# Full-array forms for the small TensorE steps, and attention masks taken from TensorE to VectorE

## What was changed

- The score masks are no longer matmuls. The table that held 0 and -30000 now holds 3e38 and 0, and VectorE takes the minimum of the 128 exponentials and the table, in place, after ScalarE has written them (352 instructions). The values of a masked step wait for it.
- LAG goes from 3 to 4.
- Small TensorE steps take the whole array of 128 by 128, with zeros in the unused rows or columns: score matmuls (96 rows before), the second compression matmul (two of 64 by 32 become one), the transpose of compressed keys, compressed scores and values, the transpose of the selection, the bias of the gating unit. Of q and k, pairs of heads are transposed together: 96 transposes in place of 192. The two copies out of PSUM that took two heads each become two instructions each.
- Tiles grow to fit, are zeroed once at the start, and `kcmpT` is cleared when a new layer begins (not all shown).

```diff
@@ -92,7 +92,7 @@
-    c["c_tri"] = np.stack([np.where(n[:, None] > n[None, :], NEG, 0.0), np.where(n[:, None] <= n[None, :], NEG, 0.0)], axis=1).reshape(128, 256).astype(np.float32)
+    c["c_tri"] = np.stack([np.where(n[:, None] > n[None, :], 0.0, 3e38), np.where(n[:, None] <= n[None, :], 0.0, 3e38)], axis=1).reshape(128, 256).astype(np.float32)
...
@@ -125,7 +125,7 @@
-LAG = 3
+LAG = 4
...
@@ -815,7 +821,7 @@
-                        pt = PT[0:32 * g + 32, k, :]
+                        pt = PT[:, k, :]
...
@@ -934,8 +940,7 @@
-                        for a in range(2):
-                            t = T.transpose(psb[0:64, b0 + 1 + k, a * 512 + i * 128:a * 512 + (i + 1) * 128], qr[:, i, 128 * k + 64 * a:128 * k + 64 * a + 64], identb[:])
+                        t = T.transpose(psb[:, b0 + 1 + k, i * 128:(i + 1) * 128], qr[:, i, 128 * k:128 * k + 128], identb[:])
...
@@ -970,30 +975,25 @@
-                r0 = 32 * g
-                for a in range(2):
-                    half = slice(64 * a, 64 * a + 64)
-                    t = T.matmul(ps[r0:r0 + 32, 3 - a, 0:64], lhsT=hid[half, :], rhs=w2kv[half, l, :], start=True, stop=True)
-                t.then_inc(*pe_cmp.inc(u, "w2"))
+                T.matmul(ps[:, 3, 0:128], lhsT=hid[:], rhs=w2kv[:, l, :], start=True, stop=True).then_inc(*pe_cmp.inc(u, "w2"))
...
-                T.transpose(psb[0:64, 0, 0:32], kcr[r0:r0 + 32, :], identb[r0:r0 + 32, r0:r0 + 32]).then_inc(*pe_cmp.inc(u, "kT"))
-
-                nk = 32 * g + 32
+                T.transpose(psb[:, 0, 0:128], kcr[:], identb[:]).then_inc(*pe_cmp.inc(u, "kT"))
+
...
-                    T.matmul(ps[0:nk, h, :], lhsT=kcmpT[:, 0:nk], rhs=qx[0:64, h, :], start=True, stop=True).then_inc(*pe_cq.inc(u, h))
+                    T.matmul(ps[:, h, :], lhsT=kcmpT[:], rhs=qx[:, h, :], start=True, stop=True).then_inc(*pe_cq.inc(u, h))
...
-                        t = T.matmul(ps[:, h, ti * 97:ti * 97 + cw], lhsT=PT[0:nk, h, ti * 128:(ti + 1) * 128], rhs=vcmp[0:nk, 0:cw], start=True, stop=True)
+                        t = T.matmul(ps[:, h, ti * 97:ti * 97 + cw], lhsT=PT[:, h, ti * 128:(ti + 1) * 128], rhs=vcmp[:, 0:cw], start=True, stop=True)
...
@@ -1018,7 +1018,7 @@
-                        t = T.transpose(psb[64:96, 3, ti * 128:(ti + 1) * 128], selb[:, ti, :], identb[:])
+                        t = T.transpose(psb[:, 3, ti * 128:(ti + 1) * 128], selw[:, 32 * ti:32 * ti + 128], identb[:])
...
@@ -1036,8 +1036,8 @@
-                        bias = sgub4[:, 2 * pr + hh, :].unsqueeze(1).to_broadcast([1, 4, 128])
-                        T.matmul(ps[64 * hh:64 * hh + 64, b0 + 2 + pr, :].rearrange("p (i t) -> p i t", i=4), lhsT=onesb[96:97, :], rhs=bias, start=True, stop=False)
+                        bias = sgub4[:, 2 * pr + hh, :].unsqueeze(1).to_broadcast([128, 4, 128])
+                        T.matmul(ps[64 * hh:64 * hh + 64, b0 + 2 + pr, :].rearrange("p (i t) -> p i t", i=4), lhsT=onesb[:], rhs=bias, start=True, stop=False)
...
@@ -1059,15 +1059,10 @@
-                    diag, edge = masked(steps[n])
...
-                        t = T.matmul(ps[:, n % 2, 0:ncol], lhsT=kwin[0:96, kt * 128:(kt + 1) * 128], rhs=qx[0:96, h, c0:c0 + ncol], start=True, stop=not (diag or edge))
+                        t = T.matmul(ps[:, n % 2, 0:ncol], lhsT=kwin[:, kt * 128:(kt + 1) * 128], rhs=qx[:, h, c0:c0 + ncol], start=True, stop=True)
...
-                        t = T.matmul(ps[:, n % 2, 0:ncol], lhsT=kslc[0:96, kt * 128:(kt + 1) * 128], rhs=qx[0:96, h, c0:c0 + ncol], start=True, stop=not (diag or edge))
-                    if diag:
-                        t = T.matmul(ps[:, n % 2, 0:128], lhsT=identb[:], rhs=tri[:, 0, :], start=False, stop=not edge)
-                    if edge:
-                        t = T.matmul(ps[:, n % 2, ncol - 128:ncol], lhsT=identb[:], rhs=tri[:, 1, :], start=False, stop=True)
+                        t = T.matmul(ps[:, n % 2, 0:ncol], lhsT=kslc[:, kt * 128:(kt + 1) * 128], rhs=qx[:, h, c0:c0 + ncol], start=True, stop=True)
...
@@ -1080,6 +1075,8 @@
+                    if any(masked(steps[n])):
+                        q.wait_ge(*dve_mask.at(N))
...
@@ -1284,7 +1281,9 @@
-                A.copy(qx[0:64, 2:4, :], psb[0:64, b0 + 2, :].rearrange("p (h t) -> p h t", h=2)).then_inc(*act_q.inc(u))
+                for a in range(2):
+                    t = A.copy(qx[0:64, 2 + a, :], psb[64 * a:64 * a + 64, b0 + 2, 0:512])
+                t.then_inc(*act_q.inc(u))
...
@@ -1309,7 +1308,7 @@
-                    t = A.activation(out=hid[half, :], in_=ps[half, 1 + a, 0:32], func=AF.Gelu_apprx_tanh, bias=cbias[half, :])
+                    t = A.activation(out=hid[half, 32 * g:32 * g + 32], in_=ps[half, 1 + a, 0:32], func=AF.Gelu_apprx_tanh, bias=cbias[half, :])
...
@@ -1317,12 +1316,11 @@
-                nk = 32 * g + 32
...
-                    A.activation(out=PT[0:nk, h, :], in_=ps[0:nk, h, :], func=AF.Exp, scale=SCALE).then_inc(*act_pc.inc(u, h))
+                    A.activation(out=PT[:, h, :], in_=ps[:, h, :], func=AF.Exp, scale=SCALE).then_inc(*act_pc.inc(u, h))
...
@@ -1737,10 +1740,11 @@
-                        V.tensor_copy(qx[0:64, 0:2, :], psb[0:64, b0 + 1, :].rearrange("p (h t) -> p h t", h=2)).then_inc(*dve_qk.inc(u, 0))
+                        V.tensor_copy(qx[0:64, 0, :], psb[0:64, b0 + 1, 0:512])
+                        V.tensor_copy(qx[0:64, 1, :], psb[64:128, b0 + 1, 0:512]).then_inc(*dve_qk.inc(u, 0))
...
-                        V.tensor_copy(kwin[0:64, g * 512:(g + 1) * 512], psb[0:64, b0 + 3, 512:1024]).then_inc(*dve_qk.inc(u, 2))
+                        V.tensor_copy(kwin[0:64, g * 512:(g + 1) * 512], psb[64:128, b0 + 3, 0:512]).then_inc(*dve_qk.inc(u, 2))
...
@@ -1758,7 +1762,7 @@
-                step(V.tensor_copy(vcmp[r0:r0 + 32, 0:64], ps[r0:r0 + 32, 2, 0:64]))
+                step(V.tensor_copy(vcmp[r0:r0 + 32, 0:64], ps[r0:r0 + 32, 3, 64:128]))
...
@@ -1770,7 +1774,9 @@
-                V.tensor_copy(kcmpT[:, r0:r0 + 32], psb[0:64, 0, 0:32]).then_inc(*dve_cmp.inc(u, "kT"))
+                if u and g == 0:
+                    V.memset(kcmpT[0:64, 32:128], 0.0)
+                V.tensor_copy(kcmpT[0:64, r0:r0 + 32], psb[0:64, 0, r0:r0 + 32]).then_inc(*dve_cmp.inc(u, "kT"))
...
@@ -1901,6 +1907,16 @@
+                    if 0 < n <= len(STEPS[g]):
+                        diag, edge = masked(STEPS[g][n - 1])
+                        if diag or edge:
+                            yield mt(u, "s", n, 1)
+                            N = FIRST[u] + n - 1
+                            _, _, _, _, qlo, qhi = STEPS[g][n - 1]
+                            pt = PT[:, N % NPT, 0:128] if diag else PT[:, N % NPT, (qhi - qlo) * 128:(qhi - qlo + 1) * 128]
+                            q.wait_ge(*act_p.at(N))
+                            q.wait_ge(*mask_in.at("all"))
+                            V.tensor_tensor(pt, pt, tri[:, 0 if diag else 1, :], op=ALU.min).then_inc(*dve_mask.inc(N))
...
```

More of the change, by code:

```diff
@@ L112 @@
     "conv_pk": [L, 128, 128], "pool_wd": [L, 128, 256], "sgu_wT": [L, 128, 512], "sgu_b": [L, 512],
-    "cmp_pe": [128, L, 32], "cmp_w1": [L, 128, 2048], "cmp_w2": [128, L, 64],
+    "cmp_pe": [128, L, 32], "cmp_w1": [L, 128, 2048], "cmp_w2": [128, L, 128],
     "w_out": [L, 4, 128, 2048], "ffn_w1": [L, 16, 128, 2048], "ffn_w2": [L, 16, 128, 2048],
@@ L348, in build_program @@
         peT = sb("peT", [128, L, 32], BF16)
-        w2kv = sb("w2kv", [128, L, 64], BF16)
+        w2kv = sb("w2kv", [128, L, 128], BF16)
         cols = sb("cols", [128, L, 18])
@@ L352, in build_program @@
         cbias, epsb = small[:, 0:1], small[:, 1:2]
-        kcmpT = sb("kcmpT", [64, 128], BF16)
+        kcmpT = sb("kcmpT", [128, 128], BF16)
         vcmp = sb("vcmp", [128, 97], BF16)
-        hid = sb("hid", [128, 32], BF16)
-        kcr = sb("kcr", [128, 64], BF16)
+        hid = sb("hid", [128, 128], BF16)
+        kcr = sb("kcr", [128, 128], BF16)
         poolh = sb("poolh", [128, 2, 16])
@@ L376, in build_program @@
         top8 = sb("top8", [128, 4, 8])
-        selb = sb("selb", [128, 4, 32], BF16)
+        selw = sb("selw", [128, 224], BF16)
         cden = sb("cden", [128, 3, 4, 4])
@@ L419, in build_program @@
         invwin, invcnt = invp[:, 0:2], invp[:, 2:34].rearrange("p (c t) -> p c t", c=2)
+        selb = selw[:, 64:192].rearrange("p (i j) -> p i j", i=4)
         sgub = kwin[96:97, 0:512]
-        sgub4 = sgub.rearrange("p (h t) -> p h t", h=4)
+        sgub4 = kwin[:, 0:512].rearrange("p (h t) -> p h t", h=4)
         const_in = dma_signal("const_in")
@@ L502, in build_program @@
         dve_sel = signal("dve_sel")
+        dve_mask = signal("dve_mask")
         dve_o = signal("dve_o")
@@ L509, in build_program @@
         dve_x2 = signal("dve_x2")
+        pool_zero = signal("pool_zero")
         pool_sguw = signal("pool_sguw")
@@ L769, in mixer @@
                 dma(out=w2kv[:], in_=P["cmp_w2"]).then_inc(*param_in.inc("all"))
+                G_.memset(kwin[96:128, :], 0.0)
```

(15 more changed lines are left out.)

## What the kernel has to compute

```python
mix = concat([y_conv, y_pool, y_sgu, y_nsa])
x = x + rms_norm(mix @ w_out, post_mix_norm)
x = x + rms_norm(square(relu(rms_norm(x) @ ffn_w1)) @ ffn_w2, post_ffn_norm)
# y_nsa: three branches, weighted by sigmoid gates and added
#  compressed: hid = gelu(blocks of 32 rows @ w1); k_cmp, v_cmp = hid @ w2; softmax(q @ k_cmp) @ v_cmp
#  selected:   softmax over the 8 blocks of 64 keys with the highest importance, kpos <= t
#  window:     softmax over the keys with 0 <= t - kpos < 512
p = softmax(where(mask, (q @ k) * 0.125, NEG_INF))
```

## Where the time went without the edit

| what | before |
|---|---|
| the three executions | 1621.33, 1698.87, 1877.47 us |
| profiled execution, its span on the slowest core | 1623.3 us (its fastest core 1612.9) |
| its mean granted TensorE clock | 0.981 |
| PE, DVE, ACT, POOL busy | 1538.7, 832.5, 810.9, 384.3 us |
| PE's share of the chain that ended last | 80% |
| the 16 DMA engines, share of the span in queues q0 and q1 | 72.7% and 17.2% |
| mask matmuls, L1068 and L1070 | 256 and 96 |
| transposes of q and k, L938 | 192 |

### Profiler output for the unedited kernel

One profiled execution on the slowest core, in us unless ns is written; L12 is line 12 of the kernel. 1 busy time (PEld: TensorE's weight loads), 2 busy tenths in 40 slices (PEclk: granted clock), 3 DMA queues, 4 the chain that ended last, 5 costly groups with the idle time before them and its releaser, 6 DMA issues.

```text
span 1623.3 us, 32720 instructions; the slowest of 8 cores (1612.9 to 1623.3 us)
## 1 busy us (share of the span) xinstructions
PE 1538.7 (95%) x10800; PEld 779.2 (48%) x10800; DVE 832.5 (51%) x1753; ACT 810.9 (50%) x1666; POOL 384.3 (24%) x894
## 2 busy tenths in 40 slices
PE   5678999999999999999999999999999999999998
PEld 3344455444554445544454445544455444554443
DVE  5566752458615585245664377344861458513612
ACT  3256375533864458643364335644376544864412
POOL 3223121142201431014231242113320142111210
PEclk9769999999999999999999999999999999999999
DMA  9868969899978998889999999979998799996893
GB/s 175 168 141 167 175 106 220 153 171 186 208 154 163 182 176 160 197 175 162 187 189 216 168 190 193 216 155 159 193 201 170 155 162 151 203 194 137 163 201 98
DMA packets 90548, 281.63 MB, mean 173 GB/s; under 512 B 14320, under 2 KB 21488, under 8 KB 90384
## 3 DMA queue, kind: packets, MB, share of 16 engines
q0 software_dynamic: 58560, 189.70, 72.7%
q1 hardware_dynamic: 31152, 89.67, 17.2%
q10 hardware_dynamic: 672, 0.17, 0.1%
HBM read 429.24 MB, written 33.55 MB: 285 GB/s over the span
## 4 chain that ended last, share of the span: by engine, by line
PE 80%; DVE 5%; ACT 4%; issue 4%; DMA 4%; POOL 1%; SPq 1%; DVEq 0%; ACTq 0%; POOLq 0%
PE ps L1174 24%; PE ps L1191 23%; PE ps L922 6%; PE ps L1132 6%; PE ps L902 5%; PE ps L1066 4%; PE ps L1086 3%; PE ps L1013 2%; PE ps L1064 2%; DMA ws<-ffn_w 1%; DMA wm<-w_feat 1%; SPq L623 1%; PE ps L1068 1%; PE ps L1140 1%; PE ps L886 1%
## 5 line engine op out<-in xcount | busy, mean ns | idle before, releaser
L1174 PE MATMUL ps<-hT,ws 128*128 128x512 bf16 x2048 | 510.9, 381 | 0.0
L1191 PE MATMUL ps<-ws,fT 128*128 128x512 bf16 x1984 | 504.0, 379 | 2.6 <-DMA ws<-ffn_w 1.8
L840 POOL DMA_DIRECT2D ws<-ffn_w x252 | 136.1, 540 | 851.2 <-PE ps L1191 470.5
L1374 ACT ACTIVATE PT<-ps 128x512 bf16<-128x512 f32 (+3 forms) x544 | 262.0, 494 | 103.5 <-PE ps L1086 69.6
L1174 PEld LDWEIGHTS ps<-hT,ws 128*128 128x128 bf16 x2048 | 175.3, 98 | 169.2 <-issue 8.9
L1191 PEld LDWEIGHTS ps<-ws,fT 128*128 128x128 bf16 x1984 | 174.3, 98 | 158.5 <-issue 4.5
L1453 ACT ACTIVATE yb<-ps 128x512 f32<-128x512 f32 x200 | 119.4, 597 | 171.4 <-PE ps L1174 157.8
L1987 DVE TENSOR_TENSOR fT<-yb 128x512 bf16<-128x512 f32 x200 | 136.0, 694 | 108.7 <-ACT yb L1453 108.3
L1086 PE MATMUL ps<-vaug,PT 128*128 128x65 bf16 x1648 | 139.3, 194 | 0.3 <-ACT RG L1349 0.3
L1086 PEld LDWEIGHTS ps<-vaug,PT 128*128 128x128 bf16 x1648 | 107.6, 98 | 60.1 <-issue 2.5
L922 PE MATMUL ps<-hT,wm 128*128 128x512 bf16 x504 | 120.4, 387 | 8.5 <-DVE qx L1740 4.4
(11 more groups left out here) (283 smaller groups left out, 1986.7 us busy)
## 6 DMA issues: line engine op xcount, KB each, us to landing
ws<-ffn_w POOLq DMA_DIRECT2D x252, 512.0 KB, 11.5
xm<-x SPq DMA_DIRECT2D x32, 512.0 KB, 11.3
x_d<-xm SPq DMA_DIRECT2D x32, 512.0 KB, 6.7
xf<-x_d SPq DMA_DIRECT2D x32, 512.0 KB, 27.1
xm<-x_d SPq DMA_DIRECT2D x32, 512.0 KB, 14.8
wm<-w_feat POOLq DMA_DIRECT2D x28, 512.0 KB, 12.3
wm<-w_out POOLq DMA_DIRECT2D x28, 512.0 KB, 16.0
x_d<-xf SPq DMA_DIRECT2D x16, 512.0 KB, 9.5
```

The source lines that it names most:

```text
L840: dma(out=ffn_slot(v, k), in_=src).then_inc(*ffn_slot_in(v, k).inc("ffn", v, k))
L1174: t = T.matmul(ps[:, 4 + n % 4, :], lhsT=w, rhs=hT2[:, c, :], start=(c == 0), stop=(c == 7))
L1191: t = T.matmul(ps[:, 4 + ti, :], lhsT=fT[:, s8 * 4 + c, ti * 128:(ti + 1) * 128], rhs=slot[:, c * 512:(c + 1) * 512], start=(s8 == 0 and c ...
L1374: A.activation(out=PT[:, N % NPT, 0:ncol], in_=ps[:, n % 2, 0:ncol], func=AF.Exp, scale=SCALE).then_inc(*act_p.inc(N))
```

## A guess before measuring

TensorE was taken to bound the kernel: 21 us of masks, 18 of array-form changes, 6 of transposes and perhaps 1 of gating bias sum to 46 us, less 9 given back, taking 1621 us to 1584, range 1566 to 1607.

## Timing with the edit

Run time went up by 0.51%.

The changed kernel took 1631.7 us in the median of six executions (1628.36 to 1861.14), the kernel before, on the same chip, 1661.36 us (1621.11 to 1879.45). Both medians hold executions in which one die ran at a lower clock; the comparison leaves those out and gives a ratio of 1.0051, 95% interval 1.0039 to 1.0063. The change made the kernel slower by half a per cent, 8 us on 1620, where 37 us faster was forecast.

The account below looks back on a forecast made before the run.

Parts of the forecast that it names:

- the mask matmuls: Attention score masks on TensorE: each of 352 occupies it for 0.06 us, so removing them saves 21 us.
- the forms' gain: Full-array TensorE steps: 18 us from 88 detours removed, 6 us from 96 transposes, perhaps 1 us from the gating bias.
- the lag without a price: Values four steps behind the scores in attention: counted as slack for the minimums, with no cost forecast.
- four steps of slack that hide the minimums: Attention: four steps, each 0.6 to 0.9 us, usually hide VectorE's 352 minimums; 9 us given back, late weights included.
- TensorE bounds the kernel, and what leaves its stream leaves the span: Whole kernel: TensorE is busy 95% of the span; work removed shortens the span unless a new wait replaces it; 46 us.
- Detours into a part of the array cost 0.2 us each, 18 us: TensorE's changes of array form: about 0.2 us in and out, some 11 a unit removed, 88 in all, 18 us.
- VectorE at 51% has room: VectorE, 51% busy, takes 352 minimums, in order behind feed-forward squares and head scaling; 9 us given back, late weights included.
- The strongest way to the other side: Late masked exponentials: values wait 0.2 us in each of 352 masked steps, 70 us against 46, 1645 us; no separate chance.
- The DMA, the other half of what was to be given back: DMA queues, busy 90% of the span: a faster TensorE meets late weights; 9 us given back together with the minimums.

## Afterwards

### Why the prediction missed

Times here are the ratio to the kernel before, times 1620 us; the changed kernel is 1628.3 us by that.

The main cause: the masks gained 17.0 us where they left TensorE and cost 19.5 us on VectorE, nearly all of it because TensorE's values waited for a few late minimums, and the fourth step of lag that they needed cost 10.2 us more. The full-array forms alone gave 4.4 us. The terms, -4.4 + 10.2 - 17.0 + 19.5, are steps from one kernel to the next, from the one before to the changed one, and so add up to the measured 8 us; in another order they can come out otherwise.

The forecast was 1584 us, 46 us gained and 9 given back. The 45 us between it and the measured time are some 21 for the forms (25 forecast, 4.4 measured), 10 for the minimums (9 forecast, with the DMA, 19.5 measured), 10 for the fourth step of lag (nothing forecast) and 4 for the mask matmuls (21 forecast, 17.0 measured). Three steps failed: the forms' gain, the lag without a price, and four steps of slack that hide the minimums.

- **TensorE bounds the kernel, and what leaves its stream leaves the span.** Right for the masks: leaving them out altogether, with four steps of lag, took 1608.8 us against 1625.8 with mask matmuls, 48 ns for each of the 352. The forecast of 0.06 us each, 21 us, was read from start to start in the timeline, and the record's 227 ns would have said 80. It failed for the forms, the next point.
- **Detours into a part of the array cost 0.2 us each, 18 us.** The local cost is there: after the change two feed-forward matmuls between transposes take 0.43 us from start to start, where ahead of a 64-column transpose they took 0.53, and the eight transposes took 0.57 where eight at 0.06 would be 0.48. The Trainium skill, "TensorEngine Tiling (Array Packing)", Key Properties, says that changing the tiling mode drains the engine. The trace agrees that a change costs time, about 0.1 us on the way in and as much on the way out; that this is a drain, no run here shows. What failed is the gain. With forms, transposes and bias together 25 us were forecast; full-array forms alone, masks still as matmuls and values three steps behind, took 1615.6 us, 4.4 less. Some 15 to 21 us did leave TensorE's stream, but its idle time rose by 10.8 us in that kernel, most of all in waits for VectorE's copy of q, GpSimd's masking, the gated values and the normed input. By these waits another engine sets the pace in those short stages, and there a shorter TensorE only waits longer. A busy share of 95% over the whole span didn't show that.
- **Four steps of slack usually hide the minimums.** This step turned the sign. "Usually" was right: 322 of 352 were in time and cost nothing. But 30 were late and cost 17.9 us of TensorE's stream, 0.6 us each, and the forecast put 9 us on this and the DMA together. With the same minimums at the same places, but no value waiting for them, the kernel took 1610.6 us and not 1628.3. The late ones stand behind longer work in VectorE's fixed order. With four steps of lag, the first scaling of a finished head in a unit, four instructions and about 2 us, stands just ahead of the minimum of step 19, with a square or two of 0.7 us or residual adds between them. That step was late in all six units built that way, once by 3.1 us, 8.3 us in all. Most of the rest was in the first unit, behind the second unit's norm and rotation, and at the start of attention in later units, behind residual adds and gating products.
- **VectorE at 51% has room.** True of its time, as the 69 us of minimums showed: with all of them kept at their places and waiting for ScalarE, but with no value waiting for them and no mask applied, the kernel took 1610.6 us, 1.8 above no minimums at all, with intervals that overlap. What costs is when a result comes, and not how much VectorE does. The Trainium skill, "VectorE: DVE Perf Modes", "The perf-mode tier table", says that a `tensor_tensor` on bf16 in SBUF runs at twice the plain rate at most. Here a minimum of 128 elements took 220 ns, and no run separates the rate from the fixed part.
- **The fourth step of lag was taken as slack with no price.** Full forms with mask matmuls took 1615.6 us with three steps and 1625.8 with four. With four in the first unit alone it took 1622.8, so 7.2 us come from that unit, whose attention shares its stretch with the second unit's head. There, with four steps in all units, the second unit's norm moved later against the rest, TensorE's transposes started 6.5 us later, and the granted clock between 100 and 120 us was 0.66 and not 0.83 (core 0). With the minimums in place the lag can't be taken back: three steps in all units took 1657.6 us, with 86 late minimums for each core.
- **The strongest way to the other side.** Values that wait for late minimums was the rival named, at 0.2 us in each of 352 steps. The cause was right and the shape wrong: 0.6 us in 30. The DMA, the other half of what was to be given back, played no part: TensorE's waits for it were 8.3 us before and 5.7 after (mean of the cores).

Open: which of the shorter TensorE steps would have left the span, as the forms were only tried together; and why minimums without any wait for ScalarE took 1614.5 us on the slowest core, where by the mean of the cores they are no slower than the others by more than 1 us. An order in which the minimums stand ahead of the scaling wasn't tried.

### What to carry to other kernels

When work moves from the engine that bounds the kernel to one that is half idle, look up what stands ahead of each new instruction in that engine's fixed order, above all the longest run, and price the late ones; the mean busy share says nothing of them. A change of lag is a change of the order of everything that is placed by it, so measure it by itself. And where stages differ, ask of every saving whether TensorE sets the pace in that very stage: of the 15 to 21 us that the forms took from its stream here, only 4 left the span.

### What the runs showed of the hardware

Behind a single wait of 2.7 us TensorE's clock fell on seven of the eight cores. Stretches of the kernel after, core 2 (busy us of the five engines, granted clock, DMA share, GB/s):

```profile
620.00:630.00 10.00, 7.90 (x54) 3.60 (x51) 7.93 (x22) 6.93 (x17) 2.89 (x7) 1.00 1.00 212
630.00:634.00 4.00, 3.06 (x16) 1.48 (x18) 2.22 (x8) 1.31 (x3) 2.08 (x7) 0.58 0.69 246
634.00:644.00 10.00, 9.94 (x81) 5.18 (x81) 7.09 (x19) 7.95 (x17) 1.07 (x2) 1.00 0.60 106
```

and the kernel before, same core and time:

```profile
630.00:634.00 4.00, 3.73 (x39) 2.04 (x37) 1.32 (x3) 3.48 (x7) 0.53 (x1) 1.00 0.68 129
```

TensorE did nothing from 628.0 to 630.7 us. From 630.0 us on the granted clock was 0.5, that is 1.2 GHz, for 3.4 us, which gives the 0.58 of the row, and then 2.4 GHz again. TensorE had work in 2.7 of these 3.4 us, so the fall can have cost up to 1.3 us more, an estimate. The same wait, 2.7 us long, stands in all eight cores; on seven of them a stretch at 1.2 GHz begins within 1 us of its end, and on core 7 none does. In the kernel before, no core has such a stretch between 600 and 640 us. So one such wait mostly, and not always, brings the lower clock here.

The second semaphore that the values wait on costs TensorE nothing that can be seen: in the 322 masked steps whose minimum was in time, the first weight load of the values came no later than the stream before it allows (-0.3 us in all). Behind the weight load of a 512-column score it comes after 216 ns in the median, in masked steps as in unmasked ones.
